# Decay levels of a two-layer hybrid decoder step: head groups taken two at a time into two banks, with the projection's unit cut into three pieces between them

## The diff under test

In each level two groups now go together: group 0 with 1, 2 with 3, 4 with 5. Head by head and chunk by chunk the matmuls alternate between the two groups, whose heads lie on different rows of the array, the first into bank 4 and the second into bank 5. A pair may start when both groups of the pair before are picked. The projection's unit, before cut at 18 of 48 matmuls (one piece ahead of group 2, the rest behind the last group), is now cut in three pieces of 16: one behind the first pair, one ahead of the second, one ahead of the third. Nothing lies behind the third pair. The vector engine's program is unchanged.

```diff
-                        for g, heads in enumerate(GROUPS):
-                            if l >= 4 and g in (2, 4):
+
+                        for g in range(0, len(GROUPS), 2):
+                            if l >= 4 and g > 0:
                                 partners(2 * (l - 4) + g // 4)
-                            if g == 2 and l < len(LEVELS) - 1:
-                                project(5 + l, 0, 18)
-                            b_ = bank[4 + gi % 2]
-                            if gi >= 2:
-                                pe.wait_ge(lv_ev, gi - 1)
-                            for i, h in enumerate(heads):
-                                r, row, n = HEAD_AT[h]
+                            if g > 0 and l < len(LEVELS) - 1:
+                                project(5 + l, 8 * g, 8 * g + 16)
+                            if gi > 0:
+                                pe.wait_ge(lv_ev, gi)
+                            for i in range(len(GROUPS[g])):
                                 for c in range(NC):
                                     o = 64 * (c % 2)
                                     col = (4 * i + c // 2) * CH
-                                    mm = nc.tensor.matmul(b_[o:o + 64, col:col + CH],
-                                                          kq[0][row:row + n, r, c * CH:(c + 1) * CH],
-                                                          kq[1][row:row + n, r, c * CH:(c + 1) * CH], start=True, stop=True)
-                            mm.then_inc(lv_mm, 1)
-                            gi += 1
+                                    for two in range(2):
+                                        r, row, n = HEAD_AT[GROUPS[g + two][i]]
+                                        mm = nc.tensor.matmul(bank[4 + two][o:o + 64, col:col + CH],
+                                                              kq[0][row:row + n, r, c * CH:(c + 1) * CH],
+                                                              kq[1][row:row + n, r, c * CH:(c + 1) * CH], start=True, stop=True)
+                                        if i == len(GROUPS[g]) - 1 and c == NC - 1:
+                                            mm.then_inc(lv_mm, 1)
+                            gi += 2
                             if l in SMALL:
...
-                        if l < len(LEVELS) - 1:
-                            project(5 + l, 18)
+                            if g == 0 and l < len(LEVELS) - 1:
+                                project(5 + l, 0, 16)
```

More of the change, by code:

```diff
@@ L783, in _ @@
                                     col = (4 * i + c // 2) * CH
-                                    mm = nc.tensor.matmul(b_[o:o + 64, col:col + CH],
-                                                          kq[0][row:row + n, r, c * CH:(c + 1) * CH],
-                                                          kq[1][row:row + n, r, c * CH:(c + 1) * CH], start=True, stop=True)
-                            mm.then_inc(lv_mm, 1)
-                            gi += 1
-                            if l in SMALL:
[L790 to L798, removed]
@@ new lines, in _ @@
+                            gi += 2
+                            if l in SMALL:
+                                if si > 0:
+                                    pe.wait_ge(ls_ev, si)
+                                for i in range(len(GROUPS[g])):
+                                    for two in range(2):
+                                        r, row, n = HEAD_AT[GROUPS[g + two][i]]
+                                        mm = nc.tensor.matmul(bank[6 + two][0:NEW, i * CH:(i + 1) * CH], kq[0][row:row + n, r, SEQ:T],
+                                                              kq[1][row:row + n, r, SEQ:T], start=True, stop=True)
+                                        if i == len(GROUPS[g]) - 1:
+                                            mm.then_inc(ls_mm, 1)
+                                si += 2
```

## What the kernel has to compute

```python
b = jnp.cumsum(gc, axis=1)
diff = b[:, :, None] - b[:, None, :]
decay = jnp.exp(jnp.where(causal, diff, -jnp.inf))
A = jnp.einsum('bthk,bshk,btshk->bths', qc, kc, decay)
o_intra = jnp.einsum('bths,bshv->bthv', A, vc)
```

## Baseline

| | |
|---|---|
| time, median of 3 runs | 2024.56 us (2021.73 to 2028.27) |
| the profiled execution | 2026.59 us, span 2025.0 us |
| mean granted TensorE clock in it | 0.927 of full |
| TensorE busy (PE) | 1884.3 us, 93% of the span |
| TensorE weight loads (PEld) | 1722.0 us, 85% |
| VectorE busy (DVE) | 865.0 us, 43% |
| ScalarE busy (ACT) | 657.1 us, 32% |
| matmuls of the levels (L784), both layers | 46.5 + 31.7 us busy |

### Its profile

The page is one execution under the profiler, slowest core; times in us unless marked ns, Lnnn a source line. Parts: engine busy times, 40 slices in busy tenths (PEclk is TensorE's granted clock), DMA queues, the critical chain, the costliest instruction groups (busy, mean ns, idle before and its releaser), DMA issues. The chain is left out here.

```text
span 2025.0 us, 36472 instructions
## 1 busy us (share of the span) xinstructions
PE 1884.3 (93%) x16096; PEld 1722.0 (85%) x16096; DVE 865.0 (43%) x1289; ACT 657.1 (32%) x961; POOL 69.5 (3%) x90
## 2 busy tenths in 40 slices
PE   5999999979799999997889999999797999999977
PEld 4988797559799999997878887965697999999977
DVE  4511475542732333335544215755436333333354
ACT  4422222443432222232344212234434222222322
POOL 0000201000000000000000002010000000000000
PEclk9998688889899999998989966979898999999989
DMA  6520407941382825341162104089314738254312
GB/s 271 185 70 28 165 3 295 346 151 53 108 306 95 303 92 208 124 168 63 56 241 97 63 14 167 2 335 335 128 56 157 254 128 282 82 208 158 134 53 102
DMA packets 72099, 308.21 MB, mean 152 GB/s; under 512 B 5760, under 2 KB 28032, under 8 KB 69760
## 3 DMA queue, kind: packets, MB, share of 16 engines
q1 hardware_dynamic: 64512, 205.55, 28.3%
q0 software_dynamic: 7424, 100.27, 13.9%
HBM read 292.83 MB, written 113.25 MB: 201 GB/s over the span
## 5 line engine op out<-in xcount | busy, mean ns | idle before, releaser
L1505 PE MATMUL pair<-x_hi_part,w_hi_part 128*128 128x288 f32 x1344 | 400.2, 298 | 17.3 <-DVE x_lo_part L1706 17.3
L1506 PE MATMUL pair<-x_lo_part,w_hi_part 128*128 128x288 f32 x1344 | 397.8, 296 | 0.0
L1507 PE MATMUL pair<-x_hi_part,w_lo_part 128*128 128x288 f32 x1344 | 396.5, 295 | 0.0
L1505 PE MATMUL pair<-u_hi_part,w_hi_part 128*128 128x288 f32 x1024 | 303.1, 296 | 0.0
L1506 PE MATMUL pair<-u_lo_part,w_hi_part 128*128 128x288 f32 x1024 | 302.1, 295 | 0.0
L1507 PE MATMUL pair<-u_hi_part,w_lo_part 128*128 128x288 f32 x1024 | 301.1, 294 | 0.0
L1505 PEld LDWEIGHTS pair<-x_hi_part,w_hi_part 128*128 128x128 f32 x1344 | 253.1, 188 | 19.4 <-issue 18.1
L1706 DVE TENSOR_TENSOR w_lo_part<-raw,w_hi_part 128x1024 fp32r<-128x1024 f32 x160 | 196.0, 1225 | 155.8 <-ACT w_hi_part L1599 155.8
L1507 PEld LDWEIGHTS pair<-x_hi_part,w_lo_part 128*128 128x128 f32 x1344 | 254.4, 189 | 0.0
L1506 PEld LDWEIGHTS pair<-x_lo_part,w_hi_part 128*128 128x128 f32 x1344 | 253.7, 189 | 0.0
L1599 ACT ACTIVATE w_hi_part<-raw 128x1024 fp32r<-128x1024 f32 x160 | 168.8, 1055 | 242.2 <-PE pair L1507 241.5
(11 more groups left out here) (220 smaller groups left out, 3079.6 us busy)
## 6 DMA issues: line engine op xcount, KB each, us to landing
raw<-w_units SPq DMA_DIRECT2D x210, 512.0 KB, 3.5
ck_out<-ck POOLq DMA_DIRECT2D x16, 3060.0 KB, 14.6
cv_out<-cv POOLq DMA_DIRECT2D x16, 3060.0 KB, 23.6
arena<-ck SPq DMA_DIRECT2D x8, 1920.0 KB, 8.1
more<-ck SPq DMA_DIRECT2D x8, 1920.0 KB, 12.0
arena<-cv SPq DMA_DIRECT2D x8, 1920.0 KB, 13.5
tail<-cv SPq DMA_DIRECT2D x8, 1920.0 KB, 11.1
y_out<-h SPq DMA_DIRECT2D x3, 2304.0 KB, 8.4
```

Source lines behind the costliest of these rows:

```text
L1505: nc.tensor.matmul(out, wh[:, cols], xh[:, k, t], start=n == 0, stop=False)
L1506: nc.tensor.matmul(out, wh[:, cols], xl[:, k, t], start=False, stop=False)
L1507: mm = nc.tensor.matmul(out, wl[:, cols], xh[:, k, t], start=False, stop=n == KT - 1)
```

## A guess before measuring

The prediction took TensorE to set the pace in the decay levels. To 2024.6 us it added 41 us of new idle time at level boundaries and took off 5 us for later levels: about 2060 us, range 2024 to 2072.

## Timing with the edit

Run time went up by 1.2%.

The changed kernel takes 2045.66 us (median of 4 runs, 2043.9 to 2051.7) against 2023.14 us of the kernel before: 1.0115 times, 95% interval 1.0083 to 1.0146, some 22.5 us slower. The profiled executions differ by 20.4 us.

A forecast was written before the change was run, and what follows sets the result against it.

The forecast's parts named there:

- The idle time: Level boundaries: TensorE runs dry through the last picks and scaling, about 3.4 us at six boundaries in two layers, 41 us.
- The 5 us taken off for the later levels: Later levels: VectorE is already close to the bound there, so about 5 us comes off the added idle time.
- The overlap: Level matmuls taken by turns on different array rows, into different banks, run concurrently; one chance in four, outside the sum.
- the 1.13 us of the attention's score matmuls: Attention scores: four 512-column matmuls on alternating row halves take 1.13 us, read as one behind the other, so no overlap.
- The 37 us worked out for full overlap: Levels: 160 matmuls take some 5.3 us; halved, that gives back 2.6 us a level, 37 us over fourteen.
- The clock: TensorE in the levels: mean granted clock 0.84; no term in the sum, only the other side's case gains a little.
- The likeliest case named in the prediction: Whole kernel: 41 us of new idle time less 5 us, no overlap, about 2060 us; slower given 0.77.
- the rival that it named for the other side: Levels: full overlap's 37 us and a little clock pay for the idle time, about 2022 us; overlap one chance in four.

## Review

### Why the prediction had the direction right and the size too large

The main cause of the 22.5 us is the cover taken from the end of the level. The projection's last 30 matmuls used to run while VectorE picked the last groups and scaled the next level; in the changed kernel nothing lies there. TensorE's idle time in the levels rose from 3.1 to 44.3 us, 43.8 of them in front of the first pair of a level, released by the scaling. With the projection's unit cut as before, 18 and 30, and the groups still taken two at a time, the kernel took 2026.2 us, 0.9971 of before; with the unit in three pieces alone, the groups one by one, it took 2091.46 us, 1.0292 of before.

- **The idle time, right.** Forecast: 3.4 us at twelve boundaries, 41 us, from the last pick to the end of the scaling. Measured: 43.8 us, 3.65 us each on average and 4.8 at most.
- **The 5 us taken off for the later levels, wrong.** VectorE was thought to bound those already. The kernel before had only 3.1 us of idle time in all its levels, and in the changed kernel the last three waits of a layer are 3.25 to 3.40 us, about the 3.4 us forecast.
- **The overlap, wrong, and the step that failed.** The prediction gave it one chance in four and no place in the sum, since it read the 1.13 us of the attention's score matmuls (four instructions of 512 columns, on the two halves of the rows in turn) as their time one behind the other. It had no price of one alone beside it. A single matmul of 512 columns takes 1.02 us in the kernel before, so two in 1.13 us had overlapped nearly fully: the witness was good and spoke for the overlap. In the changed kernel 64 level instructions take 1.16 us where 32 took 1.15, and the levels' work at the full clock falls by some 32 us (32.8 where half of the time at half clock counts as lost). The 37 us worked out for full overlap was a little high: it took 5.3 us for a level's 160 instructions, which five times 1.15 us (5.75) does not give; two groups in a row took 1.91 us, so a level takes about 4.8 and full overlap is worth about 33 us. The Trainium skill ("TensorE: Matmul & The Clock Gate", Part 3) says that tiles of the array run several matmuls concurrently. The level matmuls bear that out, and so do the score matmuls, against the prediction's reading of them.
- **The clock, left out of the sum.** Between levels 1 and 2 the granted clock goes from 1.00 to half within the wait, that is from 2.4 to 1.2 GHz, and the pair behind it runs at 0.50. Over the levels the half clock costs 33.0 us in place of 23.7. The Trainium skill says on the same page (Part 1, What's actually happening) that the clock gate follows how busy TensorE has lately been. A run of the changed kernel with 16 further matmuls in each of the twelve waits, their result unused, agrees: TensorE's busy time at half clock fell from 66.0 to 13.3 us, and the kernel was back at 2026.94 us. Waits are not all of it: the kernel before was at half clock for 47.5 us of its levels with 3.1 us of idle time, and why was not tried.

The sum for the levels is +41.2 idle, +9.3 clock, -32.8 overlap, +17.7 us; the prediction's was +41 - 5. That the time still came out slower, and inside the range, is owed to the idle time, which was rightly foreseen and larger than the overlap that was left out; the clock, left out as well, made up for a part of that. Some 2.7 us of the profiled difference lie outside the levels and were not followed. The likeliest case named in the prediction, 2060 us, needed no overlap; the rival that it named for the other side, full overlap with the clock held, about 2022 us, is close to what the kernel with unused matmuls came to.

Why the overlap brings nothing even with the cover back: with the groups taken two at a time and the unit cut as before, TensorE's busy time fell by 31.4 us, the levels by 5.6. The rest became waits, 25.4 us of them for VectorE's picks, where the kernel before had 3.1, and 3.0 us for its scaling. A level is a chain through both engines, and here a piece of the projection covered only one of its gaps at a time.

### What to carry to other kernels

Work that covers a wait has a place: before moving it, name the wait behind which it lies and what will stand there instead. A row says something about overlap only beside the price of one matmul alone: 1.13 us for two looked like no overlap until the 1.02 us of one stood beside it. Most of the waits here, of 3.25 to 4.82 us, cost more than their length, since what followed ran at half clock; look at the granted clock of the stretch behind a wait, and of stretches without one.

### What the hardware showed that was not expected

Fp32 matmuls on different rows, each into a bank of its own, overlap: at 64 output columns fully (64 instructions in 1.16 us for 32 in 1.15, both with 64 and with 32 rows a head), at 128 nearly so (two matmuls of 512 columns in 1.13 us, where one with 64 output columns alone takes 1.02). Whether they would in one bank was not tried. The two halves of the output columns overlapped already in the kernel before: its level instructions start two at a time, the pairs 0.058 us apart, and in the changed kernel they start four at a time at the same distance. Adding 192 unused matmuls made the changed kernel 18.7 us faster (2045.66 to 2026.94 us, on different chips, beside which the kernel before took 2023.14 and 2026.76 us).
